# Four of five panels of the recurrent mixer's input projection as seven half-size products

**Profile.** The page is one execution under the profiler, slowest core; times in us unless marked ns, Lnnn a source line. Parts: engine busy times, 40 slices in busy tenths (PEclk is TensorE's granted clock), DMA queues, the critical chain, the costliest instruction groups (busy, mean ns, idle before and its releaser), DMA issues.

```text
span 2390.2 us, 29652 instructions
## 1 busy us (share of the span) xinstructions
PE 2089.1 (87%) x12276; PEld 1436.0 (60%) x12276; DVE 1151.7 (48%) x2254; ACT 430.0 (18%) x886; POOL 3.7 (0%) x17
## 2 busy tenths in 40 slices
PE   7999999997666666666666699999999999999998
PEld 5787888872222222222222258878999558899953
DVE  5999897331000000011011028564877655587774
ACT  2232211220000000000000012351333014233311
POOL 0000000000000000000000000000000000000000
PEclk9999999998887778788788899999999999999999
DMA  8526545789999999999999996443554443444530
GB/s 296 192 77 218 170 141 210 261 342 428 427 428 428 428 429 429 428 429 429 429 429 427 428 407 225 168 148 122 181 173 159 179 147 117 183 160 168 177 141 18
DMA packets 149450, 643.75 MB, mean 269 GB/s; under 512 B 10405, under 2 KB 54990, under 8 KB 120926
## 3 DMA queue, kind: packets, MB, share of 16 engines
q1 hardware_dynamic: 148062, 636.76, 67.8%
q10 hardware_dynamic: 1280, 5.44, 0.6%
HBM read 641.10 MB, written 1.08 MB: 269 GB/s over the span
## 4 chain that ended last, share of the span: by engine, by line
PE 63%; DMA 31%; DVE 5%; issue 1%; ACT 0%; SPq 0%; DVEq 0%; ACTq 0%
DMA arena<-in_w_down_dram 19%; PE PS L1954 15%; PE PS L1300 13%; PE PS L1198 8%; PE PS L1998 8%; DMA arena<-in_w_up_dram 6%; DMA arena<-in_w_gate_dram 5%; PE PS L1662 3%; DVE arena L2121 2%; PE PS L1716 2%; PE PS L1920 2%; PE PS L1797 2%; PE PS L1534 1%; PE PS L1550 1%; PE PS L1654 1%; DMA arena<-in_w_ada_dram 1%
## 5 line engine op out<-in xcount | busy, mean ns | idle before, releaser
L1662 PE MATMUL PS<-arena,hT 128*32 128x512 f32 x2048 | 313.7, 755 | 155.6 <-DMA arena<-in_w_up_dram 119.1
L1662 PEld LDWEIGHTS PS<-arena,hT 128*32 128x32 f32 x2048 | 66.0, 127 | 380.7 <-DMA arena<-in_w_up_dram 193.8
L2124 DVE TENSOR_TENSOR arena<-arena 128x1024 f32<-128x1024 f32 (+2 forms) x283 | 232.2, 840 | 47.6 <-PE PS L1998 23.1
L1716 PE MATMUL PS<-arena,hT 128*32 128x512 f32 x1008 | 169.0, 805 | 93.6 <-DMA arena<-in_w_down_dram 86.4
L1300 PE MATMUL PS<-hT,arena 128*128 128x256 f32 (+1 forms) x1136 | 248.2, 380 | 0.0
L2121 DVE SCALAR_TENSOR_TENSOR arena<-arena 128x512 f32<-128x512 f32 (+2 forms) x514 | 246.4, 547 | 0.8
L2124 DVE TENSOR_TENSOR hT<-hT,PS 128x512 f32<-128x512 f32 x16 | 16.4, 1026 | 467.4 <-PE PS L1662 467.4
L1300 PEld LDWEIGHTS PS<-hT,arena 128*128 128x128 f32 (+1 forms) x1136 | 211.0, 189 | 32.0 <-issue 3.3
L1198 PE MATMUL PS<-arena 128*128 128x256 f32 (+1 forms) x864 | 188.2, 377 | 0.0
L1198 PEld LDWEIGHTS PS<-arena 128*128 128x128 f32 x864 | 160.4, 190 | 22.5 <-issue 1.7
L1954 PE MATMUL PS<-hT,arena 128*128 128x128 f32 x1408 | 164.9, 275 | 0.6 <-DVE hT L2124 0.6
(11 more groups left out here) (334 smaller groups left out, 2272.7 us busy)
## 6 DMA issues: line engine op xcount, KB each, us to landing
arena<-in_w_gate_dram SPq DMA_DIRECT2D x64, 2048.0 KB, 40.7
arena<-in_w_up_dram SPq DMA_DIRECT2D x64, 2048.0 KB, 40.7
arena<-in_w_down_dram SPq DMA_DIRECT2D x63, 2048.0 KB, 38.5
arena<-in_ffn_w_up_dram SPq DMA_DIRECT2D x32, 2048.0 KB, 8.2
arena<-in_w_in_dram SPq DMA_DIRECT2D x36, 1024.0 KB, 7.8
arena<-in_ffn_w_down_dram SPq DMA_DIRECT2D x16, 2048.0 KB, 7.9
arena<-in_w_ada_dram SPq DMA_DIRECT2D x12, 2048.0 KB, 12.0
arena<-in_ssd_w_in_dram SPq DMA_DIRECT2D x10, 2048.0 KB, 10.3
```

The lines of the kernel that those rows point to most:

```text
L1662: mm = pe.matmul(PS[32 * f:32 * f + 32, 1 + half, :], xe[:, 32 * (2 * pi + k):32 * (2 * pi + k) + 32], w[:, k, 512 * f:512 * f + 512], sta ...
L1716: mm = pe.matmul(PS[32 * q:32 * q + 32, 4 + n, :], htr[:, P * q + 32 * pi:P * q + 32 * pi + 32], w[:, q, 512 * n:512 * n + 512], start=(pi ...
L2124: return dve.tensor_tensor(o, a, b, f)
```

**Starting point.**

| | before |
|---|---|
| median of 3 runs (lowest to highest) | 2391.72 us (2390.47 to 2392.61) |
| span of the profiled execution (its own time is not listed apart) | 2390.2 us |
| PE busy | 2089.1 us (87%) |
| VectorE (DVE) busy | 1151.7 us (48%) |
| ScalarE (ACT) busy | 430.0 us (18%) |
| the mixer's projection of panels 2 to 5, with the gates (PE) | 1975.15 to 2039.3 us |
| start of the output projection (PE) | 2039.34 us |

**Task.**

```python
def rglru_mixer(u, w_in, b_in, conv_w, conv_b, w_gx, b_gx, w_ga, b_ga, lam, w_out, b_out):
    bsz, s, _ = u.shape
    proj = u @ w_in + b_in
    ybr = jax.nn.gelu(proj[..., :LRU_WIDTH].astype(jnp.float32))
    xbr = causal_dwconv(proj[..., LRU_WIDTH:], conv_w, conv_b)
    xh = xbr.reshape(bsz, s, LRU_HEADS, LRU_BLOCK)
    gx = jax.nn.sigmoid((jnp.einsum('bshi,hij->bshj', xh, w_gx).reshape(bsz, s, LRU_WIDTH) + b_gx).astype(jnp.float32))
    ga = jax.nn.sigmoid((jnp.einsum('bshi,hij->bshj', xh, w_ga).reshape(bsz, s, LRU_WIDTH) + b_ga).astype(jnp.float32))
    log_a = LRU_C * ga * jax.nn.log_sigmoid(lam.astype(jnp.float32))
    a_t = jnp.exp(log_a)
    mult = jnp.sqrt(-jnp.expm1(2.0 * log_a))
    b_t = mult * gx * xbr.astype(jnp.float32)
    _, h = lax.associative_scan(_linear_combine, (a_t, b_t), axis=1)
    out = (h * ybr).astype(u.dtype) @ w_out + b_out
    return out.astype(u.dtype)
```

**Change tried.** Each of panels 2 to 5 is split in halves along the columns, the model width and the tokens, and its eight products of half size become seven, with sums of weights (four additions of 128x1024 for each panel, into ring slots of their own, "lru_sum") and of activations (four, once) made by VectorE. Three of the seven accumulate in one PSUM bank, from which ScalarE copies the running sum out between them; VectorE joins the copies with the other banks (three joins for each panel). The order of PE, ScalarE and VectorE in the stage is written out anew, and the gates' PSUM banks go from four to three.

```diff
-TAIL = [("ssd_x", 1), ("ssd_dt", 1), ("ssd_x", 5), ("ssd_z", 4), ("ssd_out", 4), ("ffn0", 24), ("lru_in", 5),
-        ("lru_g", 1), ("lru_out", 3), ("ffn1", 24)]
+TAIL = [("ssd_x", 1), ("ssd_dt", 1), ("ssd_x", 5), ("ssd_z", 4), ("ssd_out", 4), ("ffn0", 24), ("lru_in", 2), ("lru_sum", 1),
+        ("lru_in", 1), ("lru_sum", 1), ("lru_g", 1), ("lru_in", 1), ("lru_sum", 1), ("lru_in", 1), ("lru_sum", 1), ("lru_out", 3), ("ffn1", 24)]
...
+        def l_half(j, half):
+            c = 512 * j + 256 * half + LRU_W
+            return c if c < 2 * LRU_W else c - 2 * LRU_W
+        def l_tiles(g, half):
+            m = 4 * (g + 1) + 2 * half
+            return pads[:, m % 4:m % 4 + 2, 3:3 + T] if m < NL else yb[:, m - NL:m - NL + 2, :]
+        def l_bias(m):
+            c = COL["lru_b_in_2"] + (NL + m if m < NL else m - NL)
+            return cols[:, c:c + 1]
...
-            g = ST.slots["lru_g"][0]
-            load("lru_g", 0, slot(g, NL, P), lru_gx)
-            sp.dma_start(slot(g, NL, P, NL * P), lru_ga).then_inc(slot_in[g], 16)
+                if j == 2:
+                    g = ST.slots["lru_g"][0]
+                    load("lru_g", 0, slot(g, NL, P), lru_gx)
+                    sp.dma_start(slot(g, NL, P, NL * P), lru_ga).then_inc(slot_in[g], 16)
...
-            def y_tile(t):
-                m, c = NL + t, COL["lru_b_in_2"] + t
-                act.wait_ge(*tile_done(s, used, "ly_ps", ["lru_in"], m - 3))
-                act.activation(yb[:, t, :], PS[:, m % 4, 0:T], ACT.Identity if t < N_Y_GELU else ACT.Gelu_apprx_tanh,
-                               bias=cols[:, c:c + 1]).then_inc(s["ly_ready"], 1)
+            def l_chain_copy(n, g, dst, half, scale):
+                act.wait_ge(s["chain_ps"], CHAIN + n)
+                for u in range(2):
+                    ins = act.activation(dst[:, u, :], PS[:, g % 2, P * u:P * u + P], ACT.Identity,
+                                         bias=l_bias(4 * (g + 1) + 2 * half + u), scale=scale)
+                ins.then_inc(s["chain_ev"], 1)
+            def l_p1(g):
+                l_chain_copy(4 * g if g else 1, g, l_kept[g % 2], 0, 1.0)
+            def l_u2(g):
+                if g:
+                    act.wait_ge(s["part_add"], 3 * N_SPLIT + 3 * g)
+                l_chain_copy(4 * g + 2, g, l_kept[2], 1, -1.0)
+            def l_u3(g):
+                l_chain_copy(4 * g + 3, g, l_kept[3], 1, -1.0)
+            def l_c21(g):
+                if g == 0:
+                    act.wait_ge(s["lcv_done"], 2)
+                if g == 1:
+                    act.wait_ge(s["lcv_done"], 6)
+                l_chain_copy(4 * g + 5 - (g == L_GROUPS - 1), g, l_tiles(g, 0)[:, :, P:T], 0, 1.0)
             def gate_act(h):
                 act.wait_ge(s["lg_gate_ps"], h + 1)
                 for half, (dst, b) in enumerate(((gx, "lru_b_gx_2"), (ga, "lru_b_ga_2"))):
-                    act.activation(dst[:, h, :], PS[:, 4 + h % 4, T * half:T * half + T], ACT.Sigmoid,
+                    act.activation(dst[:, h, :], PS[:, 5 + h % 3, T * half:T * half + T], ACT.Sigmoid,
                                    bias=cols[:, COL[b] + h:COL[b] + h + 1]).then_inc(s["lsig"], 1)
-            for h in range(0, NL, 2):
+            def gate_pair(h):
                 gate_act(h)
                 gate_act(h + 1)
-                if h < NL - 2:
-                    y_tile(h // 2)
+            def decay(h):
+                act.activation(la[:, h, :], ga[:, h, :], ACT.Exp, scale=lam_c[:, h:h + 1]).then_inc(s["la_act"], 1)
+                act.activation(lt[:, h, :], ga[:, h, :], ACT.Tanh, scale=lam_d[:, h:h + 1]).then_inc(s["la_act"], 1)
+            l_p1(0)
+            l_u2(0)
+            l_u3(0)
+            l_p1(1)
+            l_c21(0)
+            gate_pair(0)
+            l_u2(1)
+            gate_pair(2)
+            l_u3(1)
+            l_p1(2)
+            l_c21(1)
+            gate_pair(4)
+            gate_pair(6)
+            l_u2(2)
+            gate_pair(8)
+            l_u3(2)
             act.wait_ge(s["lam_ready"], 3)
             act.wait_ge(s["lsig"], 2 * NL)
             for h in range(NL):
-                act.activation(la[:, h, :], ga[:, h, :], ACT.Exp, scale=lam_c[:, h:h + 1]).then_inc(s["la_act"], 1)
-                act.activation(lt[:, h, :], ga[:, h, :], ACT.Tanh, scale=lam_d[:, h:h + 1]).then_inc(s["la_act"], 1)
-                if h in (4, 8, 9):
-                    y_tile((4, 8, 9).index(h) + 4)
+                decay(h)
+                if h == 1:
+                    l_p1(3)
+                if h == 3:
+                    l_c21(2)
+                if h == 6:
+                    l_u2(3)
             for h in range(NL):
                 act.wait_ge(s["lb_chain"], 2 * h + 2)
                 act.activation(lt[:, h, :], lt[:, h, :], ACT.Sqrt).then_inc(s["la_act"], 1)
-            act.wait_ge(s["ly_ready"], NL + N_Y_GELU)
-            act.activation(yb[:, 0:N_Y_GELU, :], yb[:, 0:N_Y_GELU, :], ACT.Gelu_apprx_tanh).then_inc(s["ly_ready"], 1)
-            for t in range(N_Y_GELU, NL):
-                y_tile(t)
+                if h == 1:
+                    l_u3(3)
+            l_c21(3)
+            act.wait_ge(s["part_add"], 3 * N_SPLIT + 9)
+            act.activation(yb[:, 0:L_EARLY_Y, :], yb[:, 0:L_EARLY_Y, :], ACT.Gelu_apprx_tanh).then_inc(s["ly_ready"], 1)
+            act.wait_ge(s["part_add"], 3 * N_SPLIT + 12)
+            act.wait_ge(s["chain_ev"], CHAIN + 4 * L_GROUPS)
+            act.activation(yb[:, L_EARLY_Y:NL, :], yb[:, L_EARLY_Y:NL, :], ACT.Gelu_apprx_tanh).then_inc(s["ly_ready"], 1)
...
             def lru_gate(h):
                 pe.wait_ge(s["lcv_done"], h + 1)
-                if h >= 4:
-                    pe.wait_ge(s["lsig"], 2 * (h - 3))
-                pe.matmul(PS[:, 4 + h % 4, 0:T], slot(g, NL, P)[:, h, :], xb[:, h, :], start=True, stop=True)
-                return pe.matmul(PS[:, 4 + h % 4, T:512], slot(g, NL, P, NL * P)[:, h, :], xb[:, h, :],
+                if h >= 3:
+                    pe.wait_ge(s["lsig"], 2 * (h - 2))
+                pe.matmul(PS[:, 5 + h % 3, 0:T], slot(g, NL, P)[:, h, :], xb[:, h, :], start=True, stop=True)
+                return pe.matmul(PS[:, 5 + h % 3, T:512], slot(g, NL, P, NL * P)[:, h, :], xb[:, h, :],
                                  start=True, stop=True)
-            for m in range(4, 2 * NL):
-                j, n = m // 4, m % 4
-                w = slot(ST.slots["lru_in"][j], 8, 512)
-                if n == 0:
-                    arrived("lru_in", j)
-                if m >= 8:
-                    pe.wait_ge(s["ly_ready"], m - 3)
-                mm = tile(PS[:, n, 0:T], [(w[:, k, P * n:P * n + P], hs[:, k, :]) for k in range(KD)],
-                          norm=None if m > 4 else "mix_pre1")
-                if n < 3:
-                    mm.then_inc(s["ly_ps"], 1)
-                elif j == 4:
-                    mm.then_inc(used, ST.incs["lru_in"][j] + ST.incs["lru_g"][0])
-                else:
-                    mm.then_inc(used, ST.incs["lru_in"][j])
-                if m == FIRST_GATES:
+            def l_weights(g, which):
+                if which in ("b11", "b21", "b22"):
+                    w = slot(ST.slots["lru_in"][g + 1], 8, 512)
+                    return {"b11": w[:, 0:4, 0:T], "b21": w[:, 4:8, 0:T], "b22": w[:, 4:8, T:512]}[which]
+                i = ("t1", "t2", "t3", "t4").index(which)
+                return slot(ST.slots["lru_sum"][g], 16, T)[:, 4 * i:4 * i + 4, :]
+            def l_product(bank, weights, acts, opens_bank, ready=None, gates_done=0):
+                for u in range(2):
+                    for k in range(4):
+                        if ready is not None and u == 0:
+                            pe.wait_ge(s["h_ready"], ready + k + 1)
+                        mm = pe.matmul(PS[:, bank, P * u:P * u + P], weights[:, k, P * u:P * u + P], acts[:, k, :],
+                                       start=(opens_bank and u == 0 and k == 0), stop=(k == 3), skip_group_check=True)
+                        if gates_done and u == 0 and k == 0:
+                            mm.then_inc(used, gates_done)
+                return mm
+            def l_first(g):
+                arrived("lru_in", g + 1)
+                l_product(g % 2, l_weights(g, "b11"), hs[:, 0:4, 0:P], True, None if g else NORM["mix_pre1"][3]
+                          ).then_inc(s["chain_ps"], 1)
+            def lru_gates(h0):
+                if h0 == 0:
                     pe.wait_ge(slot_in[g], ST.need["lru_g"][0])
                     pe.wait_ge(s["raw_ev"], 4 * PRE.index("mix_pre1") + 4)
-                if 0 <= m - FIRST_GATES < NL // 2:
-                    for h in (2 * (m - FIRST_GATES), 2 * (m - FIRST_GATES) + 1):
-                        lru_gate(h).then_inc(s["lg_gate_ps"], 1)
+                for h in (h0, h0 + 1):
+                    lru_gate(h).then_inc(s["lg_gate_ps"], 1)
+            def l_s1t1(n):
+                if n == 0:
```

(197 more changed lines are left out.)

**After the run.** Change in run time: +0.68%.

The kernel became slower: 2407.03 us (median of 5 runs, 2406.12 to 2408.83) against 2391.72 us (5 runs, 2388.62 to 2392.61, two more than stood in the table before), a ratio of 1.0068 with a 95% interval of 1.0057 to 1.0079. The spans of the two profiled executions are 2406.2 and 2390.2 us.

What follows compares the result with a forecast made beforehand. TensorE was taken to set the time where the change acts. Terms: -2.9 (cheaper products) + 10.5 (waits) + 0.5 (join) + 7.7 (scans) = about +16 us, giving 2407 us, range 2398 to 2417; slower 0.89.

Steps and rivals of the forecast that it cites:

- the scans, which had run beside TensorE's last products: End of the stage: scans stand behind the last panel's last join, so 7.7 us follow TensorE's last product; join 0.5 us.
- The prediction's saving on TensorE: Panels 2 to 5: each goes from 64 records, 13.9 us, to 112 records, 13.2 us; four panels give back 2.9 us.
- The waits inside the projection: TensorE waits at the first chain, the first join and in the last panel, counted as +10.5 us in the sum.
- 2.5 at the first chain: First chain of products in the stage: following the new orders, TensorE waits about 2.5 us.
- 2 at the first join: First join by VectorE, which stands behind convolutions and weight sums: TensorE waits about 2 us.
- 6 in the last panel: Last panel, whose chain stands behind ScalarE's decay and square-root work: TensorE waits about 6 us.
- The strongest rival: Joins and sums fall into VectorE's idle middle and the scans stay hidden: 2389 us; no separate chance given, faster 0.06.
- A weight sum: VectorE's added work: four additions of 1.011 us each, 12.1 us for the three panels inside the stage.

**Why the prediction was right.**

The forecast was 2407 us, the time 2407.03. The direction and the main cause were right. That the number was hit so closely is luck: the terms of the sum were off by up to 4.6 us each and made up for one another.

The main cause of the loss is the order at the end of the stage: when TensorE has done its last product of the projection, VectorE still has six scans ahead of the first piece that the output projection can take, and TensorE stands idle for 8.05 us and then starts at half its clock. The prediction said that the scans, which had run beside TensorE's last products, would now all stand behind the last panel's last join, and put 8.2 us on it. Handing each head on behind its own scan, with no work taken away, brought 2400.96 us, 6.1 us less, and shortened that wait from 8.04 to 2.12 us.

How much of this lies in the place of the scans themselves was not tried. In the kernel's text they do not read the last panel; they only stand behind its join. But VectorE's work on the decay, which the scans do need, ended at 2041.9 us, 2.5 us ahead of TensorE's last product, where before it ended at 2030.5 us, 8.8 us ahead. So moving the scans in front of that join, behind the decay, could have started them at most some 2.5 us sooner (an estimate from these rows). Why the decay ends so late was not taken apart; with the weight sums inside the stage left out the wait was still 8.04 us.

The prediction's saving on TensorE, 2.9 us, was too small. It divided a group's busy time by its count (24.9 us over 211 records, 0.118 us); but the busy time of a run of records counts the last one at its whole length (0.275 us), while the next start follows the last by some 0.11 us. Below, a row of 32 records is 3.74 us long, but the next row starts 3.58 us after it. Starts give the pace straight: 3.58 / 32 is 0.112 us each in the kernel after, against 0.216 us for the wide ones (96 from 1975.15 to 1995.88 us before). Four panels save 4 x (64 x 0.216 - 112 x 0.112) = 5.1 us.

```profile
2023.90 3.74 PE L2144 MATMUL PS<-arena 128*128 128x128 f32 x32
2027.48 1.95 PE L2144 MATMUL PS<-hT,arena 128*128 128x128 f32 x16
```

The waits inside the projection were put at 10.5 us: 2.5 at the first chain (the products that wait for ScalarE's copy of the running sum), 2 at the first join, 6 in the last panel. The rows show 7.6 us of idle time (0.4 and 2.7 at the start, 1.0 at the first join, 0.6 at the third, 0.9 and 2.0 in the last panel); counted from start to start, against the pace of the full clock, they cost 8.8 us. The last panel was over-sized. The prediction also added these waits up as if each could be saved by itself. Copying the first running sum sooner saved nothing (2407.91 us), because the next wait grew from 1.0 to 5.5 us; leaving the weight sums out by itself brought nothing that the times show (2406.47 us; 2.4 us in the trace); both together, on top of the heads handed on at once, took a further 5.6 us off, to 2395.41 us (4.9 us in the traces).

A term was missing altogether: the granted clock. After the gap of 8 us the clock was 0.50 for the next 3.6 us and 0.71 on average for 4 us more, and 64 records took 16.96 us instead of 14.05. With sixteen products of constants put into the gap, whose results nothing uses, they took 14.05 us again. Behind the first wait of 2.7 us another 32 records ran at 0.67, 1.7 us more than at the full clock; with that wait away they ran at the full pace. Together 4.6 us. The Trainium skill ("TensorE: Matmul & The Clock Gate", Part 1: The HAM clock gate) says that the array's default state is throttled and that activity releases it; the trace agrees, with 0.50 after the idle time and 1.00 where the gap was filled.

The sum as measured: -5.1 + 8.8 + 8.3 (gap, from start to start) + 4.6 = 16.6 us, less the 0.3 us that TensorE lost here before: 16.3. From panel 2's first product to the norm behind the output projection, the kernel became 16.4 us longer (98.8 to 115.2 us).

The strongest rival, at 2389 us, held that VectorE had idle time enough for the sums and that the scans would stay hidden. The scans did not stay hidden. On the sums it is half true: leaving 14.6 us of them out brought nothing by itself that the times show, so VectorE's amount of work alone is not what the kernel paid for; but the one that stands ahead of the first join held that join up once the wait in front of it was gone. A weight sum was mis-sized too, 4.04 us in the forecast (four additions of 1.011 us) and 4.88 us measured (4 x 1.222), since the mean of the group read for it mixed shapes. The Trainium skill ("VectorE: DVE Perf Modes", the section on the TRN2 errata) has (N + 151) / 0.96 ns for a float32 addition of N elements, by which 1024 elements take an estimated 1.224 us; the trace agrees with 1.222.

That the seven products with all their sums could be made to gain in this place was not tried; the kernel with the three edits together, which lacks three panels' weight sums and so part of the computation, still ended 0.21% above the kernel before.

**What to carry to other kernels.**

Before making the product cheaper on the engine that sets the time, ask whether the next stage waits for what is joined from its parts: look at what the neighbours did beside the last products, and whether they still can. Order the work behind the last join so that the first consumer gets its first piece at once; here that was worth more (6.1 us) than all that the cheaper products saved (5.1 us). Two waits one behind the other can hide each other, so an edit to one of them that brings nothing doesn't show that it costs nothing: take both away in one kernel before judging.

**What the runs showed of the hardware beyond that.**

The price of a wait came in part after it, as a lower granted clock. Behind 8.04 us of idle TensorE the next 64 records took 16.96 us in the kernel after, 16.06 us without the weight sums and 15.94 us with the first running sum copied first, against 14.05 us at the full clock: 1.9 to 2.9 us for the same gap. In all three the clock was 0.50 for the next 3.6 us; what differed is the mean of the 4 us behind that, 0.71, 0.94 and 0.98. What sets this is not shown. A gap of 2.12 us, in the kernel that handed the heads on at once, still cost 1.7 us (15.74 against 14.05 us), though the clock had been 1.00 in the gap itself.

Where TensorE came to the first join 4.5 us sooner and waited there for 5.54 us in place of 1.01, the slow records only moved: 32 behind that wait took 5.48 us, where 3.81 us stood with the shorter wait.
